# Eight of the modulation's sections as TensorE products inside the norms, another opening, other stores, first weight chunks of a norm asked for ahead of it

### What is the reference?

```python
def _rms_norm(t):
    return t * lax.rsqrt(jnp.mean(t * t, axis=-1, keepdims=True) + EPS)
def _modulation(s, w, b):                       # s = silu(c), one row; 9 sections of 1024
    return (s @ w + b).reshape(s.shape[0], N_MOD, 1, D_MODEL)
def _modulate(h, shift, scale):
    return _rms_norm(h) * (1.0 + scale) + shift
def _swiglu(h, w_in, w_out):
    g, u = jnp.split(h @ w_in, 2, axis=-1)
    return (jax.nn.silu(g) * u) @ w_out
# first_block, for each of 2 layers (x stream; the context stream likewise with modc):
h = h + 0.5 * mod[:, 2] * _swiglu(_modulate(h, mod[:, 0], mod[:, 1]), ffn_w_in[layer, 0], ffn_w_out[layer, 0])
h = h + mod[:, 5] * mixer(_modulate(h, mod[:, 3], mod[:, 4]))       # layer 0: mLSTM and gating; layer 1: attention
h = h + 0.5 * mod[:, 8] * _swiglu(_modulate(h, mod[:, 6], mod[:, 7]), ffn_w_in[layer, 1], ffn_w_out[layer, 1])
# second_block: 6 sections; mixer of latent attention and a state-space scan, then a gated convolution FFN,
# each added as x = x + mod[...] * rms_norm(out, w)
```

### What was edited?

Eight sections (section 5 of layer 0; 4, 5, 6 and 8 of layer 1; 0, 2 and 5 of the second block) move from "by sums" to "by rows", 32 chunks in all, and their products are placed inside the sums, the root and the first tiles of the norms, by a list of counts. The first weight chunks of a sublayer are asked for before its norm; the first projections of the odd mixer and the second mixer go in groups of two chunks. The opening loads its tokens in halves, has six buffers for its own row chunks (in the memory of the FFN's hidden tiles) and multiplies rows ahead of the root. The post norm scales on VectorE and adds on GpSimd and VectorE in turn; the output is stored in four pieces. Not shown: a step of the head norms prepares chunks, and some semaphores are merged.

```diff
+    def by_norms(self, at, pair, dest, bias, sections, ones, halves):
+        self.norm_rows += [(at + j, pair, dest, sec, q, bias, ones, halves) for j, sec in enumerate(sections)
+                           for q in range(D // 256)]
+
+    def norm_product(self):
+
+        if not self.norm_left:
+            return
+        self.norm_left -= 1
+        at, pair, dest, sec, q, bias, ones, halves = self.norm_rows.pop(0)
+        self.split_ahead, ahead = 0, self.split_ahead
+        i, landed, raw, _ = self.next_chunk("ada_rows", at * 4 + q, CHUNK, parts=False)
+        self.split_ahead = ahead
+        self.to_turn.append((self.rows_step(i, landed, raw, dest, sec, q, bias, pair), dest, sec, q, ones, halves))
+        self.done_with(i, ("mod_rows", i))
+
+    def norm_turn(self):
+        if self.to_turn:
+            x, dest, sec, q, ones, halves = self.to_turn.pop(0)
+            self.turn_rows(*x)
+            if q == D // 256 - 1:
+                self.section_there(dest, sec, ones, halves)
...
     def rows_now(self, at, dest, sec, q, bias):
 
         i, landed, raw, _ = self.next_chunk("ada_rows", at * 4 + q, CHUNK, parts=False)
+        x = self.rows_step(i, landed, raw, dest, sec, q, bias)
+        self.done_with(i, ("mod_rows", i))
+        return x
+
+    def rows_step(self, i, landed, raw, dest, sec, q, bias, pair=0):
         bank, bank_freed = self.banks.take()
         row, row_freed = self.temps.take()
-        self.add("mod_rows", i=i, landed=landed, w=raw.rearrange("p (k n) -> p k n", k=KD), pair=0, bank=bank,
+        self.add("mod_rows", i=i, landed=landed, w=raw.rearrange("p (k n) -> p k n", k=KD), pair=pair, bank=bank,
                  bank_freed=bank_freed, row=row, row_freed=row_freed)
-        self.done_with(i, ("mod_rows", i))
         self.banks.give(bank, ("mod_row", i))
         at = sec * KD + 2 * q
...
     def h_rstd(self, n):
+        self.norm_left = self.norm_counts.pop(0) if self.norm_counts else 0
+        self.norm_product()
         while self.square_count < KD:
             m = self.sum_square()
         self.squares = []
-        return self.drain(self.rstd_steps(self.square_bank, KD, n, D, m))
+        steps = self.rstd_steps(self.square_bank, KD, n, D, m)
+        for _ in range(2):
+            next(steps)
+            self.norm_product()
+        return self.drain(steps)
...
-    def norm(self, scale, shift, n):
+    def norm(self, scale, shift, n, products):
+
         ready = []
-        self.drain(self.norm_steps(scale, shift, n, ready, False))
+        products, self.split_ahead = products(ready), 0
+        next(products)
+        self.drain(self.norm_steps(scale, shift, n, ready))
+        self.split_ahead = 4
+        self.prepare_ahead(len(self.asked) - 1)
+        while next(products, "ended") != "ended":
+            self.norm_turn()
+        while self.to_turn:
+            self.norm_turn()
         return ready
 
-    def norm_steps(self, scale, shift, n, ready, pairs):
+    def norm_steps(self, scale, shift, n, ready, found=None):
         h, n_hi, n_lo = self.mem["h"], self.mem["n_hi"], self.mem["n_lo"]
-        inv, m = self.h_rstd(n)
+        inv, m = found or self.h_rstd(n)
+        pairs = found is not None
...
+            if k == 1 and not pairs:
+                self.norm_turn()
+                self.norm_product()
+                self.norm_turn()
+                self.norm_turn()
+                self.norm_product()
             if pairs and k % 2:
...
-            if k % 2 and k < ktiles - 1:
+            if k < ktiles - 1:
                 yield
...
     def ffn(self, w_in, w_out, dest, secs, n):
-        ready = self.norm(self.mod_scale(dest, secs[1]), self.mod_scale(dest, secs[0]), n)
+        found = [{}, {}]
+        self.low_on_pool = n == TOK
+        ready = self.norm(self.mod_scale(dest, secs[1]), self.mod_scale(dest, secs[0]), n,
+                          lambda ready: self.first_inward(w_in, n, ready, found))
+        self.side_step()
         self.hidden(w_in, w_out, n, ready, self.silu_gate,
-                    lambda k, bank, m, final: self.add_gated(bank, m, k, self.mod_scale(dest, secs[2]), n, final))
+                    lambda k, bank, m, final: self.add_gated(bank, m, k, self.mod_scale(dest, secs[2]), n, final), found)
...
         n, per = TOK, D // 256
-        self.split_ahead = 1
+        rows = {}
+
+        def scale_rows(q):
+            for sec in (1, 0):
+                f = 2 * q + 1 - sec
+                if f < FIRST:
+                    i, landed, raw = ("first", f), (f"first{q}",), self.mem["first"][f][:, :]
+                else:
+                    i, landed, raw, _ = self.next_chunk("ada_rows", sec * 4 + q, CHUNK, parts=False)
+                rows[q, sec] = self.rows_step(i, landed, raw, dest, sec, q, ("ada_b", 0))
+                if f >= FIRST:
+                    self.done_with(i, ("mod_rows", i))
+
+        def scale_shift(q):
+            for sec in (1, 0):
+                self.turn_rows(*rows[q, sec])
+            self.add("section", view=dest[:, KD + 2 * q:KD + 2 * q + 2, :], op=ALU.add, value=1.0)
+
+        def load_first(q):
+            self.add("load_first", q=q, loads=[(self.mem["first"][2 * q + 1 - sec][:, :], self.dram["ada_rows"][sec * 4 + q, :, :])
+                                               for sec in (1, 0)])
+
         ready, found = [], [{}, {}]
         self.there |= {(dest.name, 0), (dest.name, 1)}
-        norm = self.norm_steps(self.mod_scale(dest, 1), self.mod_scale(dest, 0), n, ready, True)
         products = self.first_inward(("ffn_in", 0), n, ready, found)
+        load_first(0)
+        self.load_limit = 2
+        self.load_ahead()
+        for q in range(1, FIRST // 2):
+            load_first(q)
+        self.load_limit = None
+        self.load_ahead()
+        scale_rows(0)
+        while self.square_count < KD:
+            m = self.sum_square()
+        self.squares = []
+        roots = self.rstd_steps(self.square_bank, KD, n, D, m)
+        next(roots)
+        scale_shift(0)
+        inv = self.drain(roots)
+        self.split_ahead, self.low_on_pool = 0, True
+        self.prepare_ahead(0)
+        self.split_ahead, self.low_on_pool = 1, False
+        norm = self.norm_steps(self.mod_scale(dest, 1), self.mod_scale(dest, 0), n, ready, inv)
         next(norm)
-
-        def scale_shift(q):
-            rows = [self.rows_now(sec, dest, sec, q, ("ada_b", 0)) for sec in (1, 0)]
-            for x in rows:
-                self.turn_rows(*x)
-            self.add("section", view=dest[:, KD + 2 * q:KD + 2 * q + 2, :], op=ALU.add, value=1.0)
-
-        scale_shift(0)
+        self.prepare_ahead(0)
         next(products)
         for q in range(per):
-            next(norm, None)
+            if q:
+                next(norm, None)
             if q + 1 < per:
+                scale_rows(q + 1)
+                next(products)
                 scale_shift(q + 1)
+                next(products)
             else:
                 self.split_ahead = 4
                 self.prepare_ahead(len(self.asked) - 1)
-            next(products, None)
+                self.drain(products)
         self.drain(norm)
+        self.a_free = [("mod_rows", ("first", FIRST - 1))] * A_SLOTS
         mods, mod_2 = self.mem["mods"], self.mem["mod_2"]
         second = ("ada_b", N_MOD * KD)
-        self.by_sums("ada_sums", 0, 0, mods[0], ("ada_b", 0), [2, 3, 4, 5, 6], 2, (4,), (2,))
+        self.by_sums("ada_sums", 0, 0, mods[0], ("ada_b", 0), [2, 3, 4, 6], 2, (4,), (2,))
         self.by_rows(2, mods[0], ("ada_b", 0), [7, 8], (7,), (8,))
         self.by_rows(4, mods[1], second, [0, 1, 2, 3], (1,), (2,))
-        self.by_sums("ada_sums", 5, 0, mods[1], second, [4], 2, (4,), ())
-        self.by_sums("ada_sums", 6, 0, mods[1], second, [5, 6, 7, 8], 1, (7,), (8,))
-        self.by_sums("mod_2", 0, 1, mod_2, ("b_mod", 0), [0, 1], 2, (1,), ())
-        self.by_sums("mod_2", 2, 1, mod_2, ("b_mod", 0), [2, 3, 4, 5], 1, (4,), ())
+        self.by_sums("ada_sums", 4, 0, mods[1], second, [7], 1, (7,), ())
+        self.by_sums("mod_2", 0, 1, mod_2, ("b_mod", 0), [1], 2, (1,), ())
+        self.by_sums("mod_2", 1, 1, mod_2, ("b_mod", 0), [3, 4], 1, (4,), ())
+        self.by_norms(8, 0, mods[0], ("ada_b", 0), [5], (), ())
+        self.by_norms(9, 0, mods[1], second, [4, 5, 6, 8], (4,), (8,))
+        self.by_norms(13, 1, mod_2, ("b_mod", 0), [0, 2, 5], (), ())
+        self.norm_counts = [5, 5, 5, 5, 5, 3, 2, 2]
...
+        ready = self.norm(self.mod_scale(dest, 4), self.mod_scale(dest, 3), TOK, lambda ready: self.group_steps(
+            [("odd_kv", 0, 256, store_k, TOK), ("odd_q", 0, 256, store_q(0), SEQ)], self.n_parts, ready))
...
+        found_kv, found = [], []
+        ready = self.norm(lambda k, s: wsc[:, k, s:s + 1], self.mod_scale(dest, 0), TOK, lambda ready: self.group_steps(
+            [("in_kv", 0, 256, lambda t, bank, m: found_kv.append((bank, m)), TOK),
```

(99 more changed lines are left out.)

62 lines of the change are left out of this document (29 added, 33 removed).

### What does the profiler show before the change?

The page is one execution under the profiler, slowest core; times in us unless marked ns, Lnnn a source line. Parts: engine busy times, 40 slices in busy tenths (PEclk is TensorE's granted clock), DMA queues, the critical chain, the costliest instruction groups (busy, mean ns, idle before and its releaser), DMA issues.

```text
span 2534.4 us, 33488 instructions
## 1 busy us (share of the span) xinstructions
PE 2387.5 (94%) x13930; PEld 1971.3 (78%) x13930; DVE 1354.8 (53%) x2075; ACT 960.6 (38%) x1468; POOL 698.4 (28%) x195
## 2 busy tenths in 40 slices
PE   7999999999889999999999999989999998988997
PEld 4878776887657878777788877569987876677997
DVE  4866753345657525646645615835553556623664
ACT  4221233344233222223222323644444654654553
POOL 0444342000003444443343434020002463222000
PEclk9999999999989999999999999999998998999999
DMA  7353533324442535342544432024642201112552
GB/s 296 133 185 124 197 119 146 110 94 157 153 147 100 190 134 193 145 154 82 199 158 159 168 113 92 34 100 151 203 163 87 78 27 45 59 69 100 172 189 86
DMA packets 53065, 336.50 MB, mean 133 GB/s; under 512 B 5681, under 2 KB 7729, under 8 KB 21041
## 3 DMA queue, kind: packets, MB, share of 16 engines
q1 hardware_dynamic: 52912, 334.35, 36.5%
HBM read 333.28 MB, written 1.05 MB: 132 GB/s over the span
## 4 chain that ended last, share of the span: by engine, by line
PE 78%; DVE 11%; ACT 4%; issue 3%; DMA 2%; POOL 1%; SPq 0%; DVEq 0%; ACTq 0%
PE bank L1563 77%; DVE acc L2108 2%; DMA raw<-ffn_in 2%; PE bank L1572 1%; DVE temp L2108 1%; ACT w_hi L1909 1%; DVE column L2402 1%; DVE w_lo L2120 1%; POOL w_lo L2564 1%; DVE a_lo L2183 0%; DVE l_q L2393 0%; DMA h<-tokens 0%; DVE s_y L2108 0%; DVE h L2108 0%; DVE temp L2389 0%
## 5 line engine op out<-in xcount | busy, mean ns | idle before, releaser
L2564 POOL TENSOR_TENSOR w_lo<-raw,w_hi 128x2048 fp32r<-128x2048 f32 (+4 forms) x159 | 650.5, 4095 | 1585.2 <-ACT w_hi L1909 1585.2
L1563 PE MATMUL bank<-n_hi,w_hi 128*128 128x512 f32 (+1 forms) x2312 | 820.9, 355 | 40.7 <-issue 14.0
L1563 PE MATMUL bank<-n_lo,w_hi 128*128 128x512 f32 (+1 forms) x2312 | 811.4, 351 | 0.0
L1563 PE MATMUL bank<-n_hi,w_lo 128*128 128x512 f32 (+1 forms) x2312 | 811.3, 351 | 0.0
L1909 ACT ACTIVATE w_hi<-raw 128x2048 fp32r<-128x2048 f32 (+3 forms) x251 | 420.1, 1676 | 512.9 <-PE bank L1563 266.8
L1563 PEld LDWEIGHTS bank<-n_hi,w_hi 128*128 128x128 f32 x2312 | 446.7, 193 | 115.1 <-issue 31.4
L1563 PEld LDWEIGHTS bank<-n_hi,w_lo 128*128 128x128 f32 x2312 | 445.8, 193 | 56.2
L1563 PEld LDWEIGHTS bank<-n_lo,w_hi 128*128 128x128 f32 x2312 | 446.9, 193 | 53.8
L2108 DVE SCALAR_TENSOR_TENSOR acc<-raw,silu_c,acc 128x512 f32<-128x512 f32 x336 | 353.2, 1097 | 3.6
L1563 PE MATMUL bank<-a_hi,w_hi 128*128 128x512 f32 (+1 forms) x880 | 307.7, 350 | 0.0
L1563 PE MATMUL bank<-a_hi,w_lo 128*128 128x512 f32 (+1 forms) x880 | 305.2, 347 | 0.0
(11 more groups left out here) (343 smaller groups left out, 2414.6 us busy)
## 6 DMA issues: line engine op xcount, KB each, us to landing
raw<-ffn_in SPq DMA_DIRECT2D x88, 1024.0 KB, 6.9
raw<-ada_sums SPq DMA_DIRECT2D x40, 1024.0 KB, 5.0
raw<-ada_rows SPq DMA_DIRECT2D x32, 1024.0 KB, 5.0
raw<-ffn_out SPq DMA_DIRECT2D x32, 768.0 KB, 4.3
raw<-mod SPq DMA_DIRECT2D x24, 1024.0 KB, 4.9
raw<-up SPq DMA_DIRECT2D x22, 1024.0 KB, 4.7
raw<-ffn_out SPq DMA_DIRECT2D x32, 640.0 KB, 5.1
raw<-even_in SPq DMA_DIRECT2D x12, 1024.0 KB, 5.1
```

The source lines that it names most:

```text
L1563: return pe.e.matmul(out, lhs, rhs, start=start, stop=stop, skip_group_check=True)
L2564: tt_(out, raw, hi.bitcast(F32), ALU.subtract).then_inc(*up("w_lo_pool", i))
```

### What were the times without the change?

| | before |
|---|---|
| time, median of 3 | 2535.88 us (2535.78 to 2538.99) |
| profiled execution's own time | 2536.24 us |
| its span in the trace | 2534.4 us |
| TensorE (PE) busy | 2387.5 us, 94% |
| VectorE (DVE) busy | 1354.8 us, 53% |
| ScalarE (ACT) busy | 960.6 us, 38% |
| GpSimd (POOL) busy | 698.4 us, 28% |
| mean granted clock of TensorE | 0.967 of full speed |
| read from memory | 333.28 MB |

### Did it help?

The edit saved 0.67% of the run time.

The changed kernel takes 2518.30 us in the median of four executions (2515.38 to 2521.25), against 2536.47 us (2535.78 to 2538.99) for the kernel before on the same chip: a ratio of 0.9933, interval 0.9919 to 0.9947, or 18 us less. The profiled execution took 2515.44 us, with a span of 2513.4 us. Executions of one kernel differ by up to 10 us here (2529.57 to 2539.50 us in fourteen of the kernel before), so smaller steps are read from the traces, stretch by stretch.

A forecast was written before the change was run, and what follows sets the result against it. TensorE was taken to bound nearly the whole kernel, busy 94% of the span and losing time in the norms. Terms: 19 - 6 + 5 + 8 + 3 + 4 + 3 = 36 us off, 2500 us, range 2474 to 2528.

The forecast's parts named there:

- the move of the eight sections from accumulators to row chunks: FFNs and norms: 19 us off for totals, 6 back for turns, 5 off for earlier weights, 8 off over the norms.
- the gain in the norms: Norms: row chunks fill TensorE's idle time and it falls to the lower clock less; net 8 us off.
- the size of the accumulators' totals on TensorE: Sections on accumulators: 128 matmuls over 16 sections, 605 ns each, two deep, some 2.4 us a section; 19 us off.
- give back 2.5 us a norm: Norms: TensorE, if kept busy, falls to the lower clock less, so about 2.5 us a norm return.
- The way to slower that the prediction named: Norms' chain: row chunks land late at the lower clock, 32 times 1.93 us added, about 2573 us; chance of slower 0.09.
- earlier weights: VectorE loses work that mostly lay beside TensorE, so weights come earlier; perhaps 5 us off.
- four more in each of eight sections: TensorE: four more turns a section for the moved sections; 6 us added.
- The end: End of the kernel: four stores instead of one and shared additions; 3 us off.
- The opening's first weight product: Opening: first product at 31.54 us comes at 27 to 28 with rows ahead of the root; 4 us off.
- the groups of two chunks: Two-chunk groups, counted beside the norms' gain: another 3 us off.

### Why the prediction had the side right and twice the size

The forecast was 36 us off, to 2500 us; measured were 18 us, 2518 us. Two steps failed, both in the move of the eight sections from accumulators to row chunks, which was to give 26 of the 36 us: the gain in the norms, and the size of the accumulators' totals on TensorE. With all eight sections put back to accumulators and everything else kept, the kernel took 2519.74 us, so the move gave 1.4 us, which is not told from nothing. That the measured gain still reached half of the forecast rests on a part of the change that was not in the sum, and so on luck.

**The main cause of the measured gain was not in the sum.** A single added line, which lets each step of the norms over the first mixer's heads prepare the next weight chunks, takes 8.9 us off the kernel before when it is added alone (2536.55 to 2527.62 us, 5 to 11 us by the interval), and taking it out of the changed kernel costs 6 us (2518.30 to 2524.17 us) and makes the first mixer's stretch 9.9 us longer. Before, the rounding and subtracting of an output weight chunk stood behind the scaling of the heads in the order of ScalarE and VectorE, though ScalarE sat idle for 2 to 4 us at a time there, and TensorE waited 8.3 us for it; with the line alone that wait is gone, and with the line taken out of the changed kernel it is 7.6 us. The row stood in the trace of the kernel before, as the longest wait of the mixer, and the line is part of the change; the prediction spoke of neither.

**Norms: a net gain of 8 us was forecast; the row chunks made them 11.6 us longer in sum, most of it in one.** That is the difference to the kernel with the sections put back to accumulators (248.1 to 259.7 us, and 262.4 in a second execution of the changed kernel); from the kernel before, which lacks the other parts of the change too, the norms' stretches grew by 6 us. The forecast took it that row chunks fill TensorE's idle time, keep its clock up, and so give back 2.5 us a norm. The mechanism is there: in 30 us at the first mixer's norm TensorE idled 4.5 us at a mean granted clock of 0.89 before, and idles 1.3 us at 1.00 now. The Trainium skill says on the page TensorE: Matmul & The Clock Gate, in What's actually happening, that activity releases the throttle; this trace agrees. But the returned clock pays for the chunks and no more: with all eight sections put back to accumulators, four norms took 150.3 us in sum, with twenty row chunks 152.2, and 153.8 in a second execution. So no gain was left there to count.

**One norm gave back 9.7 us.** The way to slower that the prediction named, row chunks that land late and then run at the lower clock, happened in one norm of eight, that of layer 1's last FFN: its stretch grew from 21.9 to 31.7 us. The fifth chunk needs a buffer that the first one frees, and its load stood right behind a context load of the same size; it came 10.5 us after its issue where 4.9 is the median, TensorE waited 4.9 us and fell to the lower clock. With the context load moved behind the norm the stretch was 25.8 us, though the fifth chunk still took 8.1 us to come. With four chunks there instead of five it was 22.5 us, and the kernel took 2511.6 us beside 2519.4 for the changed one on the same chip. The Trainium skill says on the page DMA: Bandwidth & Descriptors, in Queues, rings and completion order, that on each DMA engine descriptors are consumed in ring order; the late chunk behind the context load agrees with that.

**Accumulators: 24 us less in the FFNs were forecast (19 for the totals, 5 for earlier weights), 14.8 came in the two FFNs that held seven of the eight.** A section's total on TensorE was put at 2.4 us by taking its eight passes of 605 ns as two deep; the trace shows the eight in 1.06 us, so eight totals are worth 8.5 us and not 19. With their turns to columns, sections cost more: in the second of the two FFNs behind the first mixer, where TensorE never idles and has its full clock with the six sections on accumulators (344.3 us) and without them (334.0), they are 1.7 us each. The rest of the 1.7 us, 0.6, goes to a section's four turns, so that four more in each of eight sections are some 5 us by estimate, where 6 were forecast. The first of the two FFNs gave 4.6 us, of which 2.7 is less waiting for low parts of weights from GpSimd; that is what the runs show of the 5 us for earlier weights. From the kernel before the two FFNs fell by 10.0 us only, as the first of them became slower.

**The smaller terms held in the main.** The end took 2.9 us less (3 forecast). The opening's first weight product came 2.7 us earlier (4 forecast), of which the first FFN lost 1.1 again; two traces with the old opening differ by 2.2 us there (31.5 and 33.7), so it is not told how much of the 4 came. Where the groups of two chunks work, more than the 3 us forecast was gained: with the sections on accumulators, the odd mixer's norm was 3.9 us shorter than before, the odd mixer 2.1 and the second mixer's norm 1.2; that the groups did this is argued, as no run changed them alone.

As a whole, the move of the sections is worth nearly nothing. What it took from the two FFNs, 14.8 us, it gave back mostly in that one norm (8.4 us); the 1.9 us in the other norms with five chunks and the 1.8 at the post norm are no more than two traces of one kernel differ by. Some 3 us each way in the second mixer and the last FFN are the granted clock of the single executions: TensorE's idle time is the same there with the sections undone (34.0 and 3.4 us), at clocks of 0.95 and 1.00 against 0.96 and 0.98. Still open are 4 us by which the first FFN behind the first mixer became slower than before (342.6 to 346.7 us). In it TensorE waits 3.5 us for low parts from GpSimd, and did not wait before; this came neither with the sections (6.2 us with them undone) nor with the added line (0.7 with it alone), and no run shows with what.

### What carries over to other kernels?

Before summing the parts of a large change, take the longest single waits of the old trace and ask which line of the diff touches them: here one line was worth half the gain. Work put into another engine's idle time is free only up to that time; take the return of the clock and the price of the filling as one term, and count how many loads the buffers hold ahead: here the fifth load over four buffers came 8 to 10 us after its issue. A load that nothing needs yet should not be issued just ahead of one that TensorE will wait for; here that order cost 5.9 us (31.7 against 25.8).

### What did the runs show of the hardware that was not expected?

The eight passes of a total (32 of 128 output columns each, 512 elements) took 605 ns each but 1.06 us together, more than four deep, and a row chunk's sixteen passes of 379 ns took 1.07 us at the full clock. The timeline of the kernel before has the total as one line:

```profile
1181.26 1.06 PE L1563 MATMUL bank<-acc,matrices 128*32 128x512 f32 x8
```

The Trainium skill has this overlap on the page TensorE: Matmul & The Clock Gate, in Part 3: Packing small matmuls; the trace agrees. And sharing the last additions between VectorE and GpSimd sped them up little: an addition of 128x256 took VectorE 0.42 us alone before and 0.66 us beside GpSimd's 0.72 now, so that from pair to pair of tiles it was 1.47 us instead of 1.71. Timeline of the kernel before,

```profile
2523.68 0.42 DVE L2442 TENSOR_TENSOR h<-h,f_out 128x256 f32<-128x256 f32 x1
```

and of the changed kernel:

```profile
2506.78 0.72 POOL L2709 TENSOR_TENSOR h<-h,f_out 128x256 f32<-128x256 f32 x1 [0.75 <-DVE f_out L2225]
2507.12 0.66 DVE L2561 TENSOR_TENSOR h<-h,f_out 128x256 f32<-128x256 f32 x1
```
